# Memory of their own for two weight pairs of the second layer, and twelve filler matmuls, in a two-layer decoder step

## The diff under test

The second layer's `gateup1` 0 and 1 get slots 5 and 6, raw and rounded part each with memory of its own in the area of the hidden activations, behind the embeddings. Their loads wait for the last tile of the first layer's `down2`. Both are split before the root and the sigmoids of the embedding stage and no longer among them. In both layers twelve fillers are added between the last gate tile and the means.

```diff
@@ _ring
+        if L:
+            for n in range(2):
+                loads[n - len(ffn(1))] = ((L, "gateup1", n), 5 + n)
@@ build
+        beside = shared + 4 * KT * T
+        slots += [place(f"slot{5 + i}", [P, WORDS], at=beside + 4 * WORDS * i) for i in range(2)]
...
+        for i in range(2):
+            slot_hi[5 + i] = place(f"slot{5 + i}_hi", [P, WORDS], F32R, at=beside + 4 * WORDS * (2 + i))
@@ load, SyncE
-                if earlier is not None:
+                if SLOT_OF[name] >= 5:
+                    wait_of(sp, tile_done, name[0] - 1, "down2", 2 * KT - 1)
+                elif earlier is not None:
@@ embedding stage, ScalarE
+                split_hi(ahead((L, "ple", 3), 1))
+                split_hi(ahead((L, "ple", 3), 2))
                 root_of(L, "x", 3)
                 keep_r_pre(L, 3)
...
                     if j:
                         ple_square(L, j - 1)
-                    if j in (4, 6):
-                        split_hi(ahead((L, "ple", 3), j // 2 - 1))
@@ embedding stage, VectorE
                 split_lo((L, "ple", 3))
+                split_lo(ahead((L, "ple", 3), 1))
                 column_of(L, "x", 3)
+                split_lo(ahead((L, "ple", 3), 2))
                 wait_of(dve, r_pre_ready, L, 3)
...
                     if j:
                         ple_y_of(j - 1)
-                    if j == 5:
-                        split_lo(ahead((L, "ple", 3), 1))
                 ple_y_of(KT - 1)
-                split_lo(ahead((L, "ple", 3), 2))
                 norm_out(L, 3, 7, (L + 1, 0, 0) if L + 1 < LAYERS else None)
@@ embedding stage, TensorE, behind the last gate tile
+                wait_of(pe, gate_scaled, L, "ple", 2)
+                keep_going(2, 12)
                 mean(L, "y", 3, 0)
                 mean(L, "y", 3, 1)
                 spread_of_r(L, "y", 3)
```

More of the change, by code:

```diff
@@ L380, in build @@
         slots += [place(f"slot{i}", [P, WORDS], at=blocks_at + 4 * WORDS * b) for i, b in ((2, 1), (3, 2), (4, 3))]
-        slot_hi = [place(f"slot{i}_hi", [P, WORDS], F32R, at=blocks_at + 4 * WORDS * b)
-                   for i, b in enumerate((4, 5, 0, 3))]
+        beside = shared + 4 * KT * T
+        slots += [place(f"slot{5 + i}", [P, WORDS], at=beside + 4 * WORDS * i) for i in range(2)]
+        slot_hi = {i: place(f"slot{i}_hi", [P, WORDS], F32R, at=blocks_at + 4 * WORDS * b)
+                   for i, b in enumerate((4, 5, 0, 3))}
+        for i in range(2):
+            slot_hi[5 + i] = place(f"slot{5 + i}_hi", [P, WORDS], F32R, at=beside + 4 * WORDS * (2 + i))
         slot_lo = [place(f"slot{i}_lo", [P, WORDS], F32R, at=at) for i, at in enumerate(
-            (slots_at, slots_at + 4 * WORDS, blocks_at + 4 * WORDS, blocks_at + 8 * WORDS, blocks_at + 12 * WORDS))]
+            (slots_at, slots_at + 4 * WORDS, blocks_at + 4 * WORDS, blocks_at + 8 * WORDS, blocks_at + 12 * WORDS,
+             beside, beside + 4 * WORDS))]
         ple_raw, ple_lo = (place(f"ple_{a}", [P, WORDS], dt, at=ffn_small) for a, dt in (("raw", F32), ("lo", F32R)))
@@ L462, in build @@
         tokens_in = sig("tokens_in")
-        slot_in = [sig(f"slot{i}_in") for i in range(5)]
+        slot_in = [sig(f"slot{i}_in") for i in range(7)]
         ple_in = sig("ple_in")
```

## The program it belongs to

```python
    h = h + 0.5 * rmsnorm(swiglu(rmsnorm(h, n_f2_pre), w_f2_gate, w_f2_up, w_f2_down), n_f2_post)
    gate = jax.nn.sigmoid(rmsnorm(h, n_ple_pre) @ w_ple_gate)
    h = h + rmsnorm((p_emb.astype(h.dtype) @ w_ple_proj) * gate, n_ple_post)
# the next layer begins with
    h = x + 0.5 * rmsnorm(swiglu(rmsnorm(x, n_f1_pre), w_f1_gate, w_f1_up, w_f1_down), n_f1_post)
```

## Where the time went without the edit

| | |
|---|---|
| median of 3 runs | 1626.15 us (1626.04 to 1630.51) |
| the profiled execution's own time, its span | 1629.55 us, 1627.8 us |
| mean granted clock | 0.973 |
| busy: TensorE, VectorE, ScalarE, GpSimd | 1576.6, 879.0, 606.7, 482.2 us |
| granted clock at 802 to 804, 808 to 810 and 810 to 818 us (end of the first layer) | 1.00, 0.59, 0.50 |
| granted clock at 1604 to 1606, 1606 to 1608 and 1608 to 1612 us (end of the second) | 1.00, 0.77, 0.50 |
| `split_hi` and `split_lo` of one slot at the end of the first layer | 1.90 and 2.29 us |
| the last sum of squares on GpSimd, first layer and second | 3.00 and 0.86 us |
| the spread of the reciprocal root, at 815.62 us (end of the first layer) and at 1056.19 us (behind the second layer's first FFN) | 1.17 and 0.75 us |

### One profiled run, no edit

One profiled execution on the slowest core, in us unless ns is written; L12 is line 12 of the kernel. 1 busy time (PEld: TensorE's weight loads), 2 busy tenths in 40 slices (PEclk: granted clock), 3 DMA queues, 4 the chain that ended last, 5 costly groups with the idle time before them and its releaser, 6 DMA issues.

```text
span 1627.8 us, 24123 instructions
## 1 busy us (share of the span) xinstructions
PE 1576.6 (97%) x9964; PEld 1439.4 (88%) x9964; DVE 879.0 (54%) x1307; ACT 606.7 (37%) x894; POOL 482.2 (30%) x387
## 2 busy tenths in 40 slices
PE   7999999999999999999899999999999999999997
PEld 6999998668659999999899999966676799999996
DVE  4756432358753856534676553241787447564455
ACT  4533332231453532344653323222324454333363
POOL 1555201213101455400345441021321035553011
PEclk9999999999988999999999999999998799999998
DMA  8455455362134555465335545633521435555530
GB/s 236 131 156 147 125 148 129 119 140 74 52 97 112 140 151 155 123 169 174 104 104 145 141 130 148 173 108 89 143 65 33 130 104 156 155 156 146 147 122 33
DMA packets 375793, 208.02 MB, mean 128 GB/s; under 512 B 50426, under 2 KB 372900, under 8 KB 375556
## 3 DMA queue, kind: packets, MB, share of 16 engines
q1 hardware_dynamic: 373732, 199.13, 45.3%
q0 software_dynamic: 1664, 5.54, 1.2%
q10 hardware_dynamic: 288, 1.81, 0.3%
HBM read 199.60 MB, written 6.85 MB: 127 GB/s over the span
## 4 chain that ended last, share of the span: by engine, by line
PE 90%; ACT 4%; DVE 4%; issue 1%; DMA 0%; POOL 0%; SPq 0%; POOLq 0%; DVEq 0%; ACTq 0%
PE ps L1694 19%; PE ps L1695 18%; PE ps L1696 18%; PE ps L1801 8%; PE ps L1685 4%; PE ps L1975 2%; PE ps L1887 2%; PE ps L1660 1%; PE ps L1702 1%; PE ps L1706 1%; PE ps L1703 1%; PE ps L2183 1%; PE ps L2155 1%; PE ps L2185 1%; PE ps L2187 1%
## 5 line engine op out<-in xcount | busy, mean ns | idle before, releaser
L1151 DVE TENSOR_TENSOR slot_lo<-slot,slot_hi 128x2048 fp32r<-128x2048 f32 (+1 forms) x160 | 324.5, 2031 | 204.0 <-ACT slot_hi L848 203.7
L848 ACT ACTIVATE slot_hi<-slot 128x2048 fp32r<-128x2048 f32 (+1 forms) x160 | 272.6, 1704 | 397.3 <-DMA slot<-in_w_f_up 280.4
L1694 PE MATMUL ps<-u_hi,slot_hi 128*128 128x320 f32 x1344 | 419.2, 312 | 0.3 <-DVE slot_lo L1151 0.3
L1695 PE MATMUL ps<-u_lo,slot_hi 128*128 128x320 f32 x1344 | 414.2, 308 | 0.0
L1696 PE MATMUL ps<-u_hi,slot_lo 128*128 128x320 f32 x1344 | 413.4, 308 | 0.0
L714 POOL TENSOR_TENSOR hidden_tmp<-gate_out,up_out 128x320 f32<-128x320 f32 x88 | 224.9, 2555 | 267.0 <-ACT gate_out L913 266.7
L1694 PEld LDWEIGHTS ps<-u_hi,slot_hi 128*128 128x128 f32 x1344 | 252.1, 188 | 0.8 <-issue 0.8
L1696 PEld LDWEIGHTS ps<-u_hi,slot_lo 128*128 128x128 f32 x1344 | 252.4, 188 | 0.0
L1695 PEld LDWEIGHTS ps<-u_lo,slot_hi 128*128 128x128 f32 x1344 | 251.9, 187 | 0.0
L1695 PE MATMUL ps<-hidden_lo,slot_hi 128*128 128x320 f32 x704 | 217.8, 309 | 0.0
L1696 PE MATMUL ps<-hidden_hi,slot_lo 128*128 128x320 f32 x704 | 217.8, 309 | 0.0
(11 more groups left out here) (302 smaller groups left out, 2147.2 us busy)
## 6 DMA issues: line engine op xcount, KB each, us to landing
slot<-in_w_f_gate SPq DMA_DIRECT2D x88, 512.0 KB, 4.0
slot<-in_w_f_up SPq DMA_DIRECT2D x88, 512.0 KB, 5.4
slot<-in_w_f_down SPq DMA_DIRECT2D x64, 704.0 KB, 4.5
slot<-in_w_in SPq DMA_DIRECT2D x16, 1024.0 KB, 5.3
slot<-in_w_in SPq DMA_DIRECT2D x32, 256.0 KB, 4.5
slot<-in_w_ple_gate SPq DMA_DIRECT2D x8, 1024.0 KB, 5.0
state<-in_state_hgrn SPq DMA_DIRECT2D x8, 512.0 KB, 6.6
slot<-in_w_out SPq DMA_DIRECT2D x16, 256.0 KB, 4.0
```

What stands on the lines that cost most here:

```text
L848: act.activation(hi_of(name), slots[SLOT_OF[name]][:, 0:size_of(name)], ACT.Copy).then_inc(*named(hi_ready, *name))
L1151: dve.tensor_tensor(lo_of(name), slots[SLOT_OF[name]][:, 0:size_of(name)], hi_of(name).bitcast(F32), ALU.subtract).then_inc(*named(lo_read ...
L1694: pe.matmul(bank, hi(k), rhs_hi[k], start=(k == 0), stop=False)
L1695: pe.matmul(bank, hi(k), rhs_lo[k], start=False, stop=False)
```

## Expected

TensorE was taken to bound the kernel, waiting around the change. Gains of 3.6 + 2.5 + 0.7 us in the first layer and minus 0.7 plus 2.5 in the second, less 0.1, gave 8.5: 1617.6 us, range 1614.6 to 1621.6.

## Measured

Run time went down by 0.5%.

| | before | after |
|---|---|---|
| median, runs | 1626.15 us, 5 | 1617.77 us, 5 |
| lowest, highest | 1623.48, 1630.51 | 1615.97, 1622.94 |
| profiled execution's own time, span | 1629.55, 1627.8 | 1615.97, 1614.2 |
| mean granted clock | 0.973 | 0.979 |

The ratio of after to before is 0.995, with a 95% interval from 0.9926 to 0.9974: faster by about 8 us, of which the interval leaves 4 to 12.

A forecast was written before the change was run, and what follows sets the result against it.

The forecast's parts named there:

- The gap at the first layer's end shrinks to the second layer's: TensorE's idle time before the first layer's means falls from 6.7 us to the second layer's 2.4 once splits move.
- The moved splits cost 0.1 us at their new place: ScalarE halves fit its 6.9 us idle ahead of the root, VectorE halves its r_pre wait; some 0.1 us on path.
- The fillers take 3.1 us, so the means start 0.7 us late in each layer: Before the means, 24 filler records take 3.1 us against a 2.4 us gap; first layer gains 3.6, second loses 0.7.
- The clock stays at 1.00 and gives 2.5 us in each layer: With TensorE kept busy, means, fillers and spread behind both gaps run at full clock, not 0.5: 2.5 us per layer.
- The fillers behind the spread shrink and give 0.7 us more: In the first layer, the 14 fillers behind the spread shrink from 2.54 to about 1.8 us: 0.7 gained.
- The sum: First layer 3.6 + 2.5 + 0.7, second minus 0.7 plus 2.5: 8.6 us, less 0.1 for moved splits, 8.5.

## Afterwards

### Why the prediction was right in its sum, and which terms missed

The kernel became 8.4 us faster by the medians (1626.15 to 1617.77 us; ratio 0.995, interval 0.9926 to 0.9974), where 8.5 was predicted. That the two agree to 0.1 us is partly luck: the interval leaves 4 to 12 us, and two terms missed by 0.9 and 0.7 us in opposite directions. The main cause has two parts. The splits of the second layer's first two weight pairs had stretched the chain of sigmoids, products and squares at the end of the first layer; taken out of it, the last sum of squares comes 4.3 us sooner. And the fillers keep TensorE busy over the rest of the wait, so that its clock stays at 1.00 (2.4 GHz) through the means and the spread and doesn't fall to 0.50 (1.2 GHz): this gives 2.4 us in the first layer, and 0.5 to 2.5 us in the second, where the unfilled wait was short enough for the clock to fall at different points in different executions. From the gate norm's means in the first layer to the next layer's first means the profile shows 44.79 us before and 38.05 after; from the same means in the second layer to the end, 36.99 and 34.53. Together 9.2 us.

| what was run | to the next layer's means | second layer's end | whole time, ratio to before (95% interval) |
|---|---|---|---|
| before | 44.79 | 36.99 | 1 |
| memory and early loads alone | 45.28 | 35.0 | 1.0012 (1.0002 to 1.0022) |
| moved splits alone | 40.31 | 35.89 | 0.9972 (0.9961 to 0.9983) |
| twelve fillers alone | 44.80 | 34.56 | 0.9996 (0.9983 to 1.0009) |
| thirty fillers in the first layer, twelve in the second | 42.35 | 34.53 | 0.9978 (0.9967 to 0.999) |
| the change with one VectorE split put back | 40.94 | 34.56 | 0.9969 (0.9953 to 0.9984) |
| the change | 38.05 | 34.53 | 0.995 (0.9926 to 0.9974) |

Point by point:

- **The gap at the first layer's end shrinks to the second layer's.** Right. It was read from the same code in the second layer, which has no such splits. With the moved splits alone TensorE idled 2.42 us ahead of the means, instead of 6.74, and that stretch fell by 4.5 us. Half of the 4.3 us by which the last sum came sooner is one collision: before, the last sum on GpSimd and the last split on VectorE both started at 808.35 us, the sum took 3.00 us and the split 2.28. After, with VectorE free, the sum takes 0.86. With that one split put back the sum took 2.97 us again. The other 2.2 us are the chain itself, ScalarE's halves ahead of a sigmoid and VectorE's ahead of the scaling of a tile; this is read from the chain before, and no run parts the two.

The profile before, GpSimd and VectorE in the timeline, then GpSimd after:

```profile
808.35 3.00 POOL L705 TENSOR_TENSOR sumsq<-sumsq,sq 128x320 f32<-128x320 f32 x1 [1.58 <-ACT sq L891]
...
808.35 2.28 DVE L1151 TENSOR_TENSOR slot_lo<-slot,slot_hi 128x2048 fp32r<-128x2048 f32 x1
```

```profile
805.22 0.86 POOL L716 TENSOR_TENSOR sumsq<-sumsq,sq 128x320 f32<-128x320 f32 x1 [2.00 <-ACT sq L902]
```

The Trainium skill, "SBUF — State Buffer", section "Who interferes with whom", says that a VectorE instruction with two inputs in SBUF contends with a GpSimd instruction that reads SBUF. The traces agree: 3.00 us beside such a split, 0.86 without. They show the sum ending 0.72 us after the split (811.35 against 810.63, and 810.36 against 809.64 with the split put back), as though it had mostly waited for it; which of them held what, no run here tells.

- **The moved splits cost 0.1 us at their new place.** They cost nothing that shows. ScalarE's idle time ahead of the root went from 6.89 to 3.29 us, VectorE's last half ended 0.29 us before the scaling of the gate tiles could start (line below, after the change), and from the gate norm's means to the end of the last gate tile, at 804.67 us before, it takes 14.32 us both before and after.

```profile
793.61 0.89 DVE L1630 TENSOR_TENSOR gate_in<-ps,r_pre 128x320 f32<-128x320 f32 x2 [0.29 <-ACT r_pre L869]
```

- **The fillers take 3.1 us, so the means start 0.7 us late in each layer.** This step missed, and it is the larger of the two that did. The price was taken from six records that stand ahead of the spread and take 0.78 us, 0.13 each; but only the first of them is slow, behind the means. The last four of the six took 0.45 us, and 24 in a row 2.68, 0.11 each. The means start 0.26 us later in the second layer (16.99 us behind the gate norm's means, against 16.73) and not 0.7, and in the first 4.07 us earlier (16.99 against 21.06) and not 3.6. The last four of the six fillers ahead of the spread, in the chain after the change:

```profile
807.96 0.45 PE ps L1678 x4
```

- **The clock stays at 1.00 and gives 2.5 us in each layer.** Right for the two profiles: means, fillers and spread took 2.71 us together (1.25 + 0.78 + 0.68) instead of 5.38 (2.72 + 1.49 + 1.17), 2.67 less, and 2.70 less in the second layer. Of this 0.25 us is not the clock: behind the 1.85 us of waiting with one split put back the means took 1.50 us with the clock at 1.00, and 1.25 where they follow the fillers at once. That pays for the 0.26 us by which the twelve fillers outlast the wait. For the first layer the clock's part is shown apart from everything else by thirty fillers with the splits at their old places: the wait was as long as before, no window in it was below 1.00, and the stretch fell by 2.44 us. Twelve there leave 4.06 us of idleness, the clock was at 0.50 by the means, and the stretch did not move. So in the first layer the twelve fillers are worth something only together with the moved splits, in the second they work alone. In the second the size is one draw, though: the kernel before happened to lose its clock early in its profile, 0.77 in the window from 1606 to 1608 us, ahead of the means at 1607.54. Two other kernels with the same code there, without fillers, took 35.89 and 35.0 us from the gate norm's means to the end, not 36.99; against 34.5 with fillers the gain is 0.5 to 2.5 us, 1.4 in the mean of three.

- **The fillers behind the spread shrink and give 0.7 us more.** Wrong: nothing. They did shrink, from 2.74 to 1.78 us in the timeline, and the first product of the next layer started 1.82 us after the spread and not 2.29. But behind the first two pairs TensorE waited for VectorE's split of the third (0.24 us at 825.45), and from the end of the spread to the next means it took 18.35 us in both kernels. That part of the stretch is paced by VectorE and ScalarE as soon as the clock is back in time. It costs only when the clock comes back late: 18.6 us with the moved splits alone, where those fillers took 2.79 us in the chain, and 18.84 with memory and early loads alone, where they took 3.02; in the kernel before it was 2.54.

- **The sum.** In the profiles the first layer gave 4.07 for the earlier means and 2.67 for means, fillers and spread, 6.74 us; the second lost 0.26, and gained 2.70 and 0.02 behind it, 2.46 us. That is 9.2 where 8.5 was forecast: 0.9 too little for the start of the means, 0.3 too little for means, fillers and spread, 0.7 too much behind the spread, 0.1 too much for the splits. With 1.4 us for the second layer, the mean of three, the sum is 8.1, and the whole time moved by 8.4.

The same correction brings the other runs' medians near to their stretches. Against the kernels before they fell by 3.3 us with the moved splits alone (4.5 in the first stretch), 0.6 with twelve fillers alone (1.4), 3.9 with thirty (2.4 + 1.4) and 4.9 with one split put back (3.9 + 1.4); with memory and early loads alone the median rose by 1.1 (0.5). What is left is up to 1.2 us, and mostly the whole time gained less than its stretches.

What stays open: between the seven profiles the first layer's mixer takes 244.24 to 247.28 us and the second layer's 244.25 to 249.08, with the same instructions and with the clock coming back at different points, while the unchanged stretches between the other norms agree within a few hundredths. In the first layer this is no effect of the change: the kernel before and those with nothing but twelve or thirty fillers, which are the same up to there, took 245.84, 246.84 and 247.28 us. Whether an earlier arrival at the second layer's mixer shifts that on the average was not tried. It also means that the 13.6 us between the two profiled spans are not what the change is worth.

### What to carry to other kernels

A wait is worth two prices on TensorE: its own length, and the half clock of whatever stands behind it. Fill it to its end: twelve fillers that left 4 us of it idle gave nothing, the same fillers over a 2.4 us wait gave 0.5 to 2.5 us, and where they left 1.85 us idle the clock held through the means only. Fillers that outlast the wait by 0.26 us cost nothing here. And where a chain of small steps runs over several engines, keep bulk instructions out of it, on engines that it only visits as well: first of all a two-input VectorE instruction beside a GpSimd sum that ends the chain.

### What the runs showed of the hardware that was not expected

The clock fell after much shorter idling than the 6.7 us of the first layer before, and not at one point. The end of the second layer, with the same code and the same 2.4 us of idling ahead of the means (chain before, with the moved splits alone, with memory and early loads alone):

```profile
1607.54 2.72 PE ps L1660 x12
1610.26 1.49 PE ps L1668 x6
1611.75 1.19 PE ps L1676 x6
```

```profile
1602.35 1.63 PE ps L1670 x12
1603.97 1.49 PE ps L1678 x6
1605.46 1.19 PE ps L1686 x6
```

```profile
1606.04 1.50 PE ps L1671 x12
1607.54 0.78 PE ps L1679 x6
1608.31 1.29 PE ps L1687 x6
```

At half clock the three pieces take 2.72, 1.49 and 1.19 us, at full clock 1.50, 0.78 and 0.69 (the run with thirty fillers), and 1.25 for means that follow fillers at once. So it fell ahead of the means, near their end, and about the start of the spread, where the window from 1608 to 1610 us shows 0.55. After 1.85 us of idling, with one split put back, it was 1.00 from 810 to 812 us, where the means stood (810.41 to 811.91), and 0.56 from 812 to 814, although TensorE no longer idled. The Trainium skill, "TensorE: Matmul & The Clock Gate", section "What's actually happening", says of the low clock at a kernel's start that how many matmuls it covers varies between runs of the same kernel. The traces show the like for the clock's fall in these rows, and for its return in the mixers, whose times differ by 3 to 5 us.
